# Squares of two output norms added on VectorE ahead of one product on ones

## What was changed

VectorE adds the squares of the eight blocks, one by one, into those of block 0, each when ScalarE has made it. TensorE makes one product on ones from the sum, after the last block. The low parts that VectorE made in one go before the wait for the norm are now made in portions ahead of each wait for a square. TensorE still waits for the square of block o - 2 ahead of block o. Both output norms are changed; the norm between them is not.

```diff
@@ -238,6 +238,7 @@
     s_qk, s_exp, s_pv, s_recip = (sem(n) for n in ("scores", "exps", "pv_done", "sums_inverted"))
     s_rec, s_of, s_ohi, s_olo = sem("o_rec"), sem("o_f"), sem("o_hi"), sem("o_lo")
     s_ma, s_my, s_myhi, s_mylo = sem("mix_parts"), sem("mix_y"), sem("y_hi"), sem("y_lo")
+    s_y2a, s_y3a = sem("y2_sq_added"), sem("y3_sq_added")
     s_y2q, s_st2, s_std2, s_rs2 = (sem(n) for n in ("y2_sq", "stat2", "std2", "rstd2"))
     s_x1, s_x1p, s_x1q, s_x1g = (sem(n) for n in ("x1_dve", "x1_pool", "x1_sq", "x1_gained"))
     s_st3, s_std3, s_rs3, s_hn, s_hnp, s_edge = (sem(n) for n in ("stat3", "std3", "rstd3", "normed_dve", "normed_pool", "edge"))
@@ -940,7 +941,13 @@
             if o == B_PAIRS - 1:
                 modulation(2)
         y_low(KD - 1)
-        low.upto(W_UP)
+        for o in range(KD):
+            low.upto(min(W_O + o + AHEAD + 1, W_UP + 1))
+            dve.wait_ge(s_y2q, o + 1)
+            if o >= 2:
+                dve.wait_ge(s_y2a, o - 1)
+            if o:
+                dve.tensor_tensor(y2_sq[:, 0, :], y2_sq[:, 0, :], y2_sq[:, o, :], ALU.add).then_inc(s_y2a, 1)
 
         dve.wait_ge(s_std2, 1)
         dve.reciprocal(t_rstd[:], t_std[:]).then_inc(s_rs2, 1)
@@ -1018,7 +1025,13 @@
                 ada(N_LATE + i // 4)
         ff_low(NP - 1)
         modulation(5)
-        low.upto(NW)
+        for o in range(KD):
+            low.upto(W_DN + NP * (o + 1) // 8 + AHEAD)
+            dve.wait_ge(s_y3q, o + 1)
+            if o >= 2:
+                dve.wait_ge(s_y3a, o - 1)
+            if o:
+                dve.tensor_tensor(y3_sq[:, 0, :], y3_sq[:, 0, :], y3_sq[:, o, :], ALU.add).then_inc(s_y3a, 1)
         dve.wait_ge(s_std4, 1)
         dve.reciprocal(t_rstd[:, 0:OWN], t_std[:, 0:OWN]).then_inc(s_rs4, 1)
         dve.wait_ge(s_rs4, 1)
@@ -1302,16 +1315,14 @@
                 pe.wait_ge(s_ma, KD)
             if o >= 2:
                 pe.wait_ge(s_y2q, o - 1)
-                statistic(stat_bank, y2_sq, o - 2, s_st2)
             for k in range(KD):
                 if o == 0:
                     pe.wait_ge(s_mylo, k + 1)
                 m = product3(pe, ps[:, 4 + o % 2, 0:T], block(w_hi, W_O + o, k), block(w_lo, W_O + o, k), y_hi[:, k, :], y_lo[:, k, :],
                              k == 0, k == KD - 1)
             m.then_inc(s_wuse, 1)
-        for k in (KD - 2, KD - 1):
-            pe.wait_ge(s_y2q, k + 1)
-            statistic(stat_bank, y2_sq, k, s_st2)
+        pe.wait_ge(s_y2a, KD - 1)
+        pe.matmul(stat_bank, ones[:], y2_sq[:, 0, :], start=True, stop=True).then_inc(s_st2, 1)
         pe.wait_ge(s_mod, 3)
         ada_sums(3)
         ada_sums(4)
@@ -1346,7 +1357,6 @@
         for o in range(KD):
             if o >= 2:
                 pe.wait_ge(s_y3q, o - 1)
-                statistic(stat_bank[:, 0:OWN], y3_sq, o - 2, s_st4)
             for k in range(NP):
                 j, i = divmod(o * NP + k, 8)
                 if i == 0:
@@ -1359,9 +1369,8 @@
                     m.then_inc(s_wuse, 1)
                 elif k == NP - 1:
                     m.then_inc(s_dn, 1)
-        for k in (KD - 2, KD - 1):
-            pe.wait_ge(s_y3q, k + 1)
-            statistic(stat_bank[:, 0:OWN], y3_sq, k, s_st4)
+        pe.wait_ge(s_y3a, KD - 1)
+        pe.matmul(stat_bank[:, 0:OWN], ones[:], y3_sq[:, 0, :], start=True, stop=True).then_inc(s_st4, 1)
 
     with es, nc.Block() as block:
         block.sync(sync)
```

## The computation

```python
D_MODEL, SEQ, D_FF, NORM_EPS = 1024, 2048, 2816, 1e-6

def rms_norm(x, g):
    xf = x.astype(jnp.float32)
    y = xf * lax.rsqrt(jnp.mean(xf * xf, axis=-1, keepdims=True) + NORM_EPS)
    return (y * g.astype(jnp.float32)).astype(x.dtype)

        y = (g_a * y_attn + g_f * y_four) @ w_out[l]
        x = x + gate1 * rms_norm(y, mix_post_g[l])

        h = rms_norm(x, ffn_pre_g[l]) * (1.0 + scale2) + shift2
        u = depthwise_conv_centred(h @ w_up[l], conv_w[l], conv_b[l])
        a, bval = jnp.split(u, 2, axis=-1)
        y = (jax.nn.gelu(a, approximate=True) * bval) @ w_down[l]
        x = x + gate2 * rms_norm(y, ffn_post_g[l])
```

## Where the time went without the edit

| | |
|---|---|
| median of 3 runs | 660.57 us (649.54 to 662.42) |
| the profiled execution's own time | 654.18 us |
| its span, slowest core | 652.5 us (cores: 635.0 to 652.5) |
| TensorE busy | 592.2 us, 91% of the span, 4032 matmuls |
| VectorE busy | 394.3 us, 60% |
| ScalarE busy | 303.1 us, 46% |
| TensorE in the chain that ended last | 71% |
| fp32 matmuls on ones of line 1042 | 48 for 24 sums: 8 for each output norm and 8 for the norm between them |

### Its profile

The page is one execution under the profiler, slowest core; times in us unless marked ns, Lnnn a source line. Parts: engine busy times, 40 slices in busy tenths (PEclk is TensorE's granted clock), DMA queues, the critical chain, the costliest instruction groups (busy, mean ns, idle before and its releaser), DMA issues.

```text
span 652.5 us, 9833 instructions; the slowest of 8 cores (635.0 to 652.5 us)
## 1 busy us (share of the span) xinstructions
PE 592.2 (91%) x4032; PEld 553.3 (85%) x4032; DVE 394.3 (60%) x554; ACT 303.1 (46%) x559; POOL 58.5 (9%) x33
## 2 busy tenths in 40 slices
PE   7878999976966999889999998989999999999993
PEld 7878888864766988879999997969999999999992
DVE  1575611558375389857765267077899999874424
ACT  4762201565353532355444335546766666664420
POOL 0000023111010352113000012200000000000000
PEclk9987787886876999999999999979999999999997
DMA  8999699100331273263760044411877675545521
GB/s 254 332 315 314 188 299 303 50 0 7 123 130 32 98 215 108 97 226 113 212 192 2 0 152 142 159 65 34 290 234 224 213 255 181 185 162 181 175 66 64
DMA packets 28844, 104.32 MB, mean 160 GB/s; under 512 B 3968, under 2 KB 4864, under 8 KB 27392
## 3 DMA queue, kind: packets, MB, share of 16 engines
q1 hardware_dynamic: 28800, 103.69, 49.8%
HBM read 102.63 MB, written 1.05 MB: 159 GB/s over the span
## 4 chain that ended last, share of the span: by engine, by line
PE 71%; DVE 10%; ACT 7%; DMA 7%; issue 3%; SPq 2%; DVEq 0%; ACTq 0%
PE ps L88 14%; PE ps L89 14%; PE ps L90 13%; PE ps L1256 9%; PE ps L1092 8%; DMA x_pair<-in_x_pairs 5%; ACT w_hi L310 2%; PE ps L1239 2%; PE ps L1238 2%; PE ps L1197 2%; PE ps L1042 2%; DMA w_st<-in_w_stream 2%; DVE w_lo L313 2%; PE ps L1067 2%; PE ps L1049 1%
## 5 line engine op out<-in xcount | busy, mean ns | idle before, releaser
L88 PE MATMUL ps<-h_hi,w_hi 128*128 128x260 f32 x480 | 138.0, 287 | 13.5 <-DVE w_lo L313 12.5
L313 DVE TENSOR_TENSOR w_lo<-w_st,w_hi 128x1024 fp32r<-128x1024 f32 x90 | 109.1, 1220 | 59.7 <-ACT w_hi L310 59.5
L89 PE MATMUL ps<-h_lo,w_hi 128*128 128x260 f32 x480 | 137.0, 285 | 0.0
L90 PE MATMUL ps<-h_hi,w_lo 128*128 128x260 f32 x480 | 136.2, 284 | 0.0
L310 ACT ACTIVATE w_hi<-w_st 128x1024 fp32r<-128x1024 f32 x106 | 110.9, 1051 | 14.8 <-DMA w_st<-in_w_stream 14.8
L88 PEld LDWEIGHTS ps<-h_hi,w_hi 128*128 128x128 f32 x480 | 91.4, 190 | 16.1 <-DVE w_lo L313 12.9
L89 PEld LDWEIGHTS ps<-h_lo,w_hi 128*128 128x128 f32 x480 | 91.3, 190 | 1.6
L90 PEld LDWEIGHTS ps<-h_hi,w_lo 128*128 128x128 f32 x480 | 91.6, 191 | 0.0
L1092 PE MATMUL ps<-wkv,xt 128*128 128x256 f32 x256 | 71.3, 449 | 1.7 <-DVE g_lo L766 1.7
L1092 PEld LDWEIGHTS ps<-wkv,xt 128*128 128x128 f32 x256 | 58.2, 229 | 12.3 <-issue 1.7
L1256 PE MATMUL ps<-p_f,v 128*128 128x260 f32 x256 | 66.5, 383 | 1.7 <-ACT p_f L629 1.7
(11 more groups left out here) (187 smaller groups left out, 1048.1 us busy)
## 6 DMA issues: line engine op xcount, KB each, us to landing
w_st<-in_w_stream SPq DMA_DIRECT2D x106, 512.0 KB, 4.1
ada_mid<-in_w_ada SPq DMA_DIRECT2D x24, 512.0 KB, 6.1
x_pair<-in_x_pairs SPq DMA_DIRECT2D x8, 1024.0 KB, 23.3
ada_early<-in_w_ada SPq DMA_DIRECT2D x16, 512.0 KB, 17.6
xt<-in_x_t SPq DMA_DIRECT2D x16, 512.0 KB, 14.9
ada_late<-in_w_ada SPq DMA_DIRECT2D x8, 512.0 KB, 6.6
pos<-in_pos SPq DMA_DIRECT2D x1, 1056.0 KB, 8.3
x_own<-in_x_own SPq DMA_DIRECT2D x1, 1040.0 KB, 16.1
```

What stands on the lines that cost most here:

```text
L88: pe.matmul(out, w_hi, x_hi, start=first, stop=False)
L89: pe.matmul(out, w_hi, x_lo, start=False, stop=False)
L90: return pe.matmul(out, w_lo, x_hi, start=False, stop=last)
L313: self.engine.tensor_tensor(w_lo[u][:], w_st[u][:], w_hi[u][:], ALU.subtract)\
```

## Measured

The edit saved 0.65% of the run time.

The changed kernel took 649.43 us (median of 20 runs, 645.14 to 671.47), the kernel before 653.61 us in 20 runs (649.54 to 667.13). The ratio is 0.9935, 95% interval 0.9912 to 0.9959: 0.65% faster, 4.2 us, and less than 2%. The interval allows a gain of 2.7 to 5.8 us. In some executions of either kernel the cores of one die have a lower granted clock than the others and the time is some per cent longer; the ratio compares the rest alone. The profiled execution took 649.87 us, its slowest core 648.3 us.

What follows compares the result with a forecast made beforehand. It took TensorE, busy throughout at full clock around both norms, as the bound: 5.2 us won less 0.9 us for last additions gives 4.3 us off 660.57 us; it predicted 655.0 us, range 644.0 to 661.5 us.

Steps and rivals of the forecast that it cites:

- its level: Whole kernel: a predicted time of 655.0 us, range 644.0 to 661.5 us, 91% chance of staying within 2%.
- The price of a product: Between blocks 2 to 7 of both projections: each product on ones holds the chain 0.44 or 0.43 us, 5.2 us to win.
- The seventh and eighth product bring nothing: End of each projection: no gain, the seventh runs while ScalarE makes the last square, the eighth stays as the single product.
- The additions between blocks are free: Both output norms: six of seven added VectorE additions per norm end behind products still running.
- The last addition: Between last square and product on ones, each norm: some 0.45 us with the handover, 0.9 us in all.
- No low part comes late: Both projections: VectorE makes low parts in the same order, each group ahead of a square's wait, so none should come later.
- The way to a slower time: After the last block: TensorE idles, clock falls earlier, following products run some 10 us twice as long; about 666 us.
- The starting value: Whole kernel before the change: 660.57 us, the time from which the 4.3 us gain was counted as 0.7%.

## Review

### Why the prediction was right, and where its level was off

**The main cause.** The kernel became 4.2 us faster because TensorE, which sets the time in both projections, no longer makes six fp32 products on ones between the blocks of each. In the mean of the eight cores first to last copy fell from 22.5 to 20.1 us in the output projection and from 57.4 to 54.8 us in the down projection. With six idle products on ones put back per norm, and VectorE still adding the squares, those stretches went back to 22.6 and 57.4 us.

**The price of a product: right, a little large in one projection.** It was read as a step of 0.44 us in the chain of the output and 0.43 us in that of the down projection, 5.2 us for twelve. The stretches shortened by 2.43 + 2.61 = 5.0 us. A block of the down projection became 0.44 us shorter, one of the output projection only 0.41 us (3.31 to 2.90 us). Where the other 0.03 us went was not tried. The form is the reason for the price: in fp32 a product on ones is two instructions and a step of 0.44 us; with squares and ones in rounded fp32 it is one and a step of 0.12 us, a ratio of 3.7. The Trainium skill, FP8 and Floating Point Precision, section TensorE Precision Notes, says that true fp32 makes four passes through the array, and names a reduced form that truncates fp32 to FP22. The measured ratio of 3.7 comes near four.

**The seventh and eighth product bring nothing: right.** In the kernel before they stand behind the last block's products, and the prediction gave nothing for dropping the seventh, as TensorE waits there for the last square. With only the last block's product kept and no additions, last copy to square root took 1.55 and 1.54 us, as before.

**The additions between blocks are free: right.** Without any additions the two stretches of products took 20.15 and 54.83 us in the mean of the cores, with them 20.10 and 54.82 us.

**The last addition: right.** It was put at 0.45 us per norm, from a like addition of 0.42 us and a handover, 0.9 us for both. Last copy to square root rose from 1.55 to 2.01 us and from 1.54 to 2.00 us, 0.46 us each, 0.9 us for both. With the last square going through the ones in a product of its own, in place of that addition, it was 1.55 and 1.54 us again.

**No low part comes late: right.** Between the first and the last copy of either projection of the changed kernel the profile shows no wait of TensorE, on all eight cores.

**The way to a slower time: its condition came true, its cost did not.** It was that a longer wait of TensorE after the last block lets the granted clock fall earlier, so that some 10 us of the next products run at the lower level, in all about 666 us. The clock did fall earlier. Over the first 4 us from the output projection's square root its mean over the eight cores was 0.71, before 0.87; from 6 to 8 us on it was 0.50, the lower level (1.2 GHz), on every core of both kernels, and from 14 us on 1.00. With the wait shortened again, by the last square's own product, that mean was 0.87, and with the idle products beside the additions 0.72. The 12 us from the square root on the slowest core, columns as in the busy times of the result, first of the kernel before, then of the changed one:

```profile
428.20:440.20 12.00, 9.29 (x47) 7.91 (x46) 11.43 (x16) 5.06 (x9) 0.00 (x0) 0.72 0.10 40
```

```profile
426.00:438.00 12.00, 10.92 (x45) 9.60 (x45) 10.70 (x15) 5.05 (x9) 0.00 (x0) 0.57 0.06 22
```

What waits on TensorE in that stretch is the middle norm's eight products on ones, sixteen instructions in fp32, which the change left as they were. They are one step of the chain, first in the kernel before, then in the changed one:

```profile
434.30 6.08 PE ps L1042 x16
```

```profile
432.09 6.53 PE ps L1055 x16
```

Most of this step ran at the lower level in both kernels, so the earlier fall had little left to slow. On the profiled slowest core it is 0.45 us longer; in the mean of the eight cores the stage from the first squares to the middle norm's square root took 7.1 us before and 6.8 us in the changed kernel, and the way on to the first convolution 12.2 us in both.

**What was off: the level.** The predicted gain was 4.3 us and the measured 4.2 us, with 4.1 us by the stages; but the predicted time, 655.0 us, lay 5.6 us above the measured 649.43 and even above the 653.61 us that the kernel before took. The starting value missed: three runs with a median of 660.57 us, where 20 runs gave 653.61 us. Why the prediction said 655.0 us and not 660.57 - 4.3 = 656.3 us it did not say. The difference says nothing of the change. That the time fell into the range of 644.0 to 661.5 us says little either, for the 653.61 us of the kernel before lie in it too. That the gain was met to 0.1 us by whole times that allow 2.7 to 5.8 us is luck; the stages are what bears it out.

### What to carry to other kernels

Where TensorE is busy throughout at its full clock, every instruction in its stream has a price. Read that price as the step in the chain (here 0.44 us), not as the instructions' own durations (here 0.38 us for each of two, which overlap with their neighbours), and check it by how much shorter a block becomes (0.41 and 0.44 us). An fp32 product that only sums partitions was a step of 0.44 us here and one in rounded fp32 0.12 us (use that where its precision is enough). Sum its inputs on an engine that waits anyway, and give the last input a product of its own, so that no addition stands on the path at the end (1.55 us from last copy to square root in place of 2.01). Look for the same form elsewhere: the norm between the two still makes eight such products, 6.1 us of the chain in the kernel before, at the lower clock for the most part. Summing those on VectorE was not tried. To judge a change of under 1% in a kernel whose whole time swings by more, compare the stages around the change on all cores.

### What the runs showed of the hardware that was not expected

The spread between cores and runs lies almost wholly ahead of the output projection. In the kernel that kept only the last block's product, the spans and mean granted clocks of two cores were:

```profile
core 5: 661.8 us, clock 0.870
...
core 7: 630.0 us, clock 0.960
```

Core 5 came to its first copy of the output projection at 418.5 us and core 7 at 385.6 us, 32.9 us apart; from there to the end they took 243.3 and 244.4 us. The granted clock that differs is that of the earlier stages, though the cores run the same program: 0.81 on core 5 and 0.98 on core 7 over the first 100 us, 0.82 and 1.00 from 200 to 300 us, and 0.98 on both from 418.5 to 630 us. Cores 5 and 7 belong to one die, and from 200 to 300 us cores 2, 3, 4 and 5 were at 0.82 and the other four at 0.97 to 1.00, so the lower clock did not take a whole die. Why it differs was not tried.
